# A decoder layer on eight cores: early gates through three buffers, the spatial norm on ScalarE, the additive term on GpSimd, gate tiles and one modulation row moved

## The chip, the cores and the metric

The kernel runs on all 8 cores of one Trainium2 chip, each core on half of one sequence (1024 tokens, and 128 tokens of halo ahead of them). The metric is device time in microseconds of the slowest core. The cores exchange nothing.

## The reference

One layer, in float32 at its boundary, matmuls in bf16 in the kernel:

```python
mod = silu(c) @ w_ada + b_ada; shift, scale, gate = split(mod, 3)
h = rms_norm(x, norm_g) * (1 + scale) + shift
z = h @ w_in                        # 2048 -> 5376
q, k, v, g_attn, u, v_s, g_sgu = split(z)
attn = sliding_window_sink_attention(q, k, v, sinks) * silu(g_attn)
# causal inside each 128-token chunk, one w_s for each of 8 channel groups
mixed = einsum(tril(w_s), layer_norm(v_s)) + b_s
sgu = u * mixed * silu(g_sgu)
y = concat(attn, sgu) @ w_out
x = x + gate * y
return rms_norm(x, final_g)
```

## The kernel before

TensorE's work is a fixed list of groups g, written out by hand, and everything else is hung on it. A group is 32 matmuls (16 steps kc of the inner dimension, two of 512 columns each) into one of two pairs of PSUM banks, `pr(g) = g % 2`. So group g+2 can only start when group g's pair is read out; `emptied(e, g)` is that wait.

- **Opening.** SyncE loads eight blocks of x. For each, ScalarE squares it, GpSimd forms the reciprocal root, VectorE scales it into `xn`, TensorE transposes it, and ScalarE and VectorE copy the halves into `hT`. After block 7 TensorE forms row 0 of the modulation, `scale_row(0)`, from the weight tile `sc0`, ScalarE copies it (`mod_row`), TensorE turns it into columns (`scale_cols`), and VectorE and ScalarE scale `hT`. Then come the partial sums of q and u in four quarters (`PARTS`), with the loads `q` and `u0` in quarters.
- **Groups 12 to 21** are u, k, v and the first three groups GA of the attention's gate. The shift is not yet added to h there; these three are kept as `raw` (`gate raw`, bf16), and corrected later. After group 21 the last shift tile, the row `SHM`, is copied by ScalarE (`mod_row(SHM, ...)`), turned into columns, and run through the weights as six rows, which give the row `COM` of corrections.
- **Groups 22 to 26** (GB0 to VS0) are the other five gate groups. ScalarE takes the tanh, VectorE computes (tanh+1)*value (`dve_ga`). One buffer `tnh` serves the three raw groups and the five new ones in turn: raw 0, 22, raw 1, 23, raw 2, 24.
- **Groups 27 to 34** (VS0 to GS0) are v_s, one group for each 128-token chunk. VectorE takes `bn_stats` (two) and `bn_aggr`, GpSimd adds EPS and raises to -1/2, and VectorE writes `vn` (L737).
- **Gate tiles.** The adaLN gate's four rows lie beside the groups in `GATE_AT = {28: 0, 30: 1, 31: 2, 34: 3}`: at kc 9 of such a group TensorE waits for the other pair of banks, runs 16 small matmuls into it, ScalarE copies them out (`mod_row(GTM + t, ...)`), and the next group's `begin` waits for that copy, as the banks are its own. Their weight tiles `g0` to `g3` are loaded by GpSimd's queue.
- **Groups 35 to 42** (GS0 to OUT0) are the spatial gate; after them come 16 output groups and the final norm.
- **Attention** runs in 32 units beside all this. `STEP_POS` puts step k at a group and a kc, 0.722 groups apart: step 7 at (28, kc 8), 8 at (29, 4), 9 at (29, 15), 11 at (31, 7), 12 at (32, 2), 15 at (34, 5), 16 at (35, 0). At step k TensorE does the values of unit k-3, the scores of k and the transposes of k-2. The scores of k wait until ScalarE has taken the exponentials of k-1 (`exps(k-1)`: four scalings of the unit before, four exponentials).
- **The additive term R** is rowsum * ln_b + sgu_b. `Wlow` and the row sums are formed by VectorE at group 32 (`W_AT`), go to DRAM and back as a broadcast, and VectorE makes R in eight operations in its iteration of group 37 (`R_AT`). ScalarE halves it there (`copy(R, R, 0.5)`), ahead of that group's tanh. R is needed from group 42 on.

Each engine runs its own program in order: one loop over g, in which its waits stand.

Of the kernel before, what the change touches and what calls it, by code (L numbers as in the profile page):

```python
# [33 lines left out]
GATE_AT = {28: 0, 30: 1, 31: 2, 34: 3}  # L34
# [4 lines left out]
W_AT, WT_AT, R_AT = 32, 33, 37  # L39
# [63 lines left out]
def build_nc():  # L103
# [87 lines left out]
    raw_a = arena("raw", 2048)  # L191
    raw = [part(R_a, 0, [T], BF16), part(R_a, 2048, [T], BF16), part(raw_a, 0, [T], BF16)]
# [145 lines left out]
    def emptied(e, g):  # L338
# [31 lines left out]
    with nc.Block() as block:  # L370

        @block.sync
        def _(e):
# [11 lines left out]
            for t in range(4):  # L385
                if t == 1:
                    e.wait_ge(pe_g, done(VS0 + 1))
                    e.dma_start(out=Wnat, in_=sw_d.rearrange("g t s -> t g s")).then_inc(d_w, 16)
                if t == 3:
                    e.wait_ge(dve_w, 8)  # L390
                    e.dma_start(out=rsum_d, in_=rsw).then_inc(d_rs, 16)
                    e.wait_ge(d_rs, 16)
                    e.dma_start(out=rsb.rearrange("p a b -> p (a b)"), in_=rsum_d.rearrange("t g -> (t g)").partition_broadcast(128)).then_inc(d_cst, 16)
                    e.wait_ge(pe_w, 1)
                    e.dma_start(out=sbb, in_=sb_d.partition_broadcast(128)).then_inc(d_cst, 16)
# [28 lines left out]
        def _(e):  # L424
# [76 lines left out]
            for b in range(NB):  # L501
# [15 lines left out]
            gate_sum(2)  # L517
            gate_sum(3)
# [45 lines left out]
        def _(e):  # L564
# [50 lines left out]
            mod_row(0, SC0 + 1, bank(6))  # L615
# [14 lines left out]
            for g in range(U4, GB0):  # L630
# [40 lines left out]
            tan = 0  # L671
            for g in range(GB0, OUT0):
                if g < GB0 + 3:
                    c = g - GB0
                    e.wait_ge(act_z, c + 1)
                    e.wait_ge(dve_ga, tan)
                    e.activation(out=tnh, in_=raw[c], func=AF.Tanh, scale=0.5).then_inc(act_t, 1)
                    tan += 1
                for k in steps(g, False):
                    if g not in GATE_AT and g != WT_AT or STEP_POS[k][1] <= 9:  # L680
# [723 lines left out]
```

## Time and profile before

| what | value |
|---|---|
| time, median of 3 | 566.83 us (565.09 to 566.95) |
| profiled execution | 566.0 us, its span on the slowest core 564.5 us |
| spans of the cores | 556.7 to 564.5 us |
| TensorE matmul busy | 495.3 us, 88% of the span |
| VectorE, ScalarE, GpSimd busy | 53%, 34%, 23% |
| DMA | 86.19 MB, mean 153 GB/s |
| chain that ended last | PE 63%, DVE 12%, DMA 10%, issue 6%, ACT 6% |

The granted clock of a stretch is a mean between 1.00 (2.4 GHz) and 0.50 (1.2 GHz). "Idle before" in a row is the time the engine stood still just before the instruction, with what released it. All times are from the span's start on core 0 unless another core is named.

### The profile page before, as it was taken

How to read it: one execution, taken by the hardware profiler on the slowest of the kernel's cores; microseconds unless marked ns; L12 is line 12 of the kernel's file. 1: busy time of each engine (PE TensorE's matmuls, PEld its weight loads, DVE VectorE, ACT ScalarE, POOL GpSimd, SP SyncE). 2: the span in 40 equal slices, each digit the busy share in tenths (PEclk: the TensorE clock that was granted, in tenths of full speed). 3: DMA queues.
4: the chain of work that ended last, by engine and by line, in shares of the span. 5: the costliest groups of instructions: out<-in, count | busy, mean ns of one | idle time of the engine just before them, and what ended most of it. 6: DMA issues, size and time to landing. Idle time of an engine off the chain costs nothing.

```text
span 564.5 us, 9438 instructions; the slowest of 8 cores (556.7 to 564.5 us)
## 1 busy us (share of the span) xinstructions
PE 495.3 (88%) x2951; PEld 236.8 (42%) x2951; DVE 300.2 (53%) x583; ACT 191.9 (34%) x542; POOL 129.0 (23%) x151
## 2 busy tenths in 40 slices
PE   1436999999999998978999977996998999999993
PEld 1323444444444743533434433342443444444442
DVE  1443056676521203554666775467577757855545
ACT  4662410012000105446535344355454255222222
POOL 5115000000210021100010200202002544566664
PEclk9999999999999997998999998998899999999998
DMA  8999999999999989999919698097994960564313
GB/s 234 273 247 161 158 161 159 159 158 190 160 162 156 163 132 158 141 162 162 146 23 138 89 160 155 3 149 137 158 171 87 234 188 2 224 224 149 150 75 149
DMA packets 58223, 86.19 MB, mean 153 GB/s; under 512 B 1680, under 2 KB 47920, under 8 KB 54976
## 3 DMA queue, kind: packets, MB, share of 16 engines
q0 software_dynamic: 51904, 55.61, 70.5%
q1 hardware_dynamic: 5968, 29.41, 15.1%
q10 hardware_dynamic: 304, 0.57, 0.3%
q8 instruction: 26, 0.43, 0.3%
q14 instruction: 21, 0.17, 0.1%
HBM read 132.74 MB, written 8.46 MB: 250 GB/s over the span
## 4 chain that ended last, share of the span: by engine, by line
PE 63%; DVE 12%; DMA 10%; issue 6%; ACT 6%; POOL 1%; DVEq 1%; ACTq 0%; SPq 0%; POOLq 0%
PE pp L1055 61%; DMA aT<-x 5%; DMA ring<-w_ada 5%; ACT late L668 3%; DVE pp L881 2%; ACT late L702 1%; DVE late L740 1%; DVE sb_nmax L889 1%; DVE aT L740 1%; ACT vn L580 1%; PE pp L1166 1%; DVE hTa L737 1%; DVE aT L737 1%; DVE raw L972 1%; DVE qT L737 1%
## 5 line engine op out<-in xcount | busy, mean ns | idle before, releaser
L1055 PE MATMUL pp<-hTa,ring 128*128 128x512 bf16 x736 | 166.6, 385 | 2.4 <-DVE hTa L737 2.4
L1055 PE MATMUL pp<-ring,aT 128*128 128x512 bf16 (+1 forms) x528 | 113.2, 373 | 1.0 <-DVE mrow L740 1.0
L1055 PEld LDWEIGHTS pp<-hTa,ring 128*128 128x128 bf16 x736 | 72.1, 99 | 89.1 <-issue 9.0
L1055 PEld LDWEIGHTS pp<-ring,aT 128*128 128x128 bf16 x528 | 50.8, 98 | 57.1 <-issue 1.9
L659 ACT ACTIVATE late<-late,sb_rden 128x128 bf16<-128x128 bf16 x128 | 40.9, 390 | 90.1 <-DVE sb_rden L896 90.1
L1055 PE MATMUL pp<-ring,hTa 128*128 128x512 bf16 x256 | 59.8, 386 | 0.3 <-ACT mrow L566 0.3
L668 ACT ACTIVATE late<-pp,sb_nmax 128x129 bf16<-128x129 f32 x128 | 45.5, 370 | 30.7 <-DVE sb_nmax L889 30.7
L553 POOL TENSOR_TENSOR hTa<-hTa 128x512 f32<-128x512 f32 x31 | 49.2, 1606 | 14.3 <-DMA hTa<-x 7.5
L1105 PE MATMUL pp<-sb_ident,aT 128*128 128x128 bf16 x128 | 14.9, 309 | 31.9 <-DVE aT L737 31.9
L718 ACT ACTIVATE cacta<-hTa 128x512 bf16<-128x512 f32 (+1 forms) x32 | 20.0, 624 | 56.0 <-POOL hTa L553 55.4
L731 DVE TENSOR_TENSOR hTa<-pp,gatea 128x512 f32<-128x512 f32 (+1 forms) x33 | 22.1, 671 | 28.9 <-PE pp L1055 27.0
L1055 PEld LDWEIGHTS pp<-ring,hTa 128*128 128x128 bf16 x256 | 24.5, 99 | 30.8 <-issue 5.7
L1055 PE MATMUL pp<-hTa,aT 128*128 128x512 bf16 x128 | 29.8, 379 | 0.9 <-DVE aT L740 0.6
L1105 PEld LDWEIGHTS pp<-sb_ident,aT 128*128 128x128 bf16 x128 | 13.0, 143 | 33.4 <-issue 33.4
L668 ACT ACTIVATION_READ_ACCUMULATOR late<-pp,sb_nmax 128x1 f32 x128 | 26.0, 203 | 0.0
L889 DVE TENSOR_REDUCE sb_nmax<-pp 128x4 f32<-128x516 f32 x32 | 22.3, 696 | 6.0 <-DVE pp L734 5.7
L737 DVE TENSOR_SCALAR aT<-aT,sb_rstd 128x2048 bf16<-128x2048 f32 x8 | 10.3, 1286 | 28.5 <-POOL sb_rstd L469 28.5
L881 DVE COPY_PREDICATED pp<-sb_mcur,pp 128x512 f32<-128x512 uint32 x32 | 21.8, 681 | 5.5 <-PE pp L1055 5.1
L740 DVE SCALAR_TENSOR_TENSOR qT<-pp,qT 128x512 f32<-128x512 f32 (+1 forms) x24 | 16.6, 691 | 14.3 <-PE pp L1055 12.5
L740 DVE SCALAR_TENSOR_TENSOR hTa<-hTa,sb_frs 128x2048 f32<-128x2048 f32 (+1 forms) x8 | 21.3, 2660 | 3.6 <-POOL sb_frs L539 2.8
L503 POOL TENSOR_SCALAR raw<-raw 128x1 f32<-128x1 f32 x8 | 1.5, 188 | 93.7 <-DVE raw L974 93.7
L430 POOL DMA_DIRECT2D ring<-w_ada x9 | 10.2, 1135 | 49.7 <-PE pp L1055 49.2
(166 smaller groups left out, 572.3 us busy)
## 6 DMA issues: line engine op xcount, KB each, us to landing
ring<-w_ada POOLq DMA_DIRECT2D x9, 2048.0 KB, 36.5
ring<-w_in POOLq DMA_DIRECT2D x5, 2048.0 KB, 19.7
aT<-x SPq DMA_DIRECT2D x8, 1024.0 KB, 10.0
ring<-w_out POOLq DMA_DIRECT2D x4, 2048.0 KB, 25.4
hTa<-x SPq DMA_DIRECT2D x8, 1024.0 KB, 5.3
y<-hTa SPq DMA_DIRECT2D x7, 1024.0 KB, 4.2
vn<-w_ada POOLq DMA_DIRECT2D x3, 2048.0 KB, 30.7
ring<-w_in POOLq DMA_DIRECT2D x4, 1024.0 KB, 45.3
```

What stands on the lines that cost most here:

```text
L430: e.dma_start(out=out, in_=src_of[name]).then_inc(d_ring[slot], 16)
L553: e.tensor_tensor(out=xd[b % 3][:, sl(bt, 512)], in0=xd[b % 3][:, sl(bt, 512)], in1=tmp[n % 2], op=ALU.add).then_inc(pool_a, 1)
L659: e.activation(out=P[:, (i - 1) % 3, k, 0:128], in_=P[:, (i - 1) % 3, k, 0:128], func=AF.Copy, scale=rden[:, (i - 1) % 3, k:k + 1]).then_i ...
L668: e.activation(out=P[:, i % 3, k, 0:129], in_=SC[:, k, 0:129], func=AF.Exp, bias=nmax[:, i % 3, k:k + 1], accum_out=den[:, i % 3, k:k + 1] ...
L718: e.activation(out=sqo[:, 0:o.stop - o.start], in_=xd[b % 3][:, o], func=AF.Square, accum_out=fss[:, b, bt:bt + 1]).then_inc(act_fs, 1)
L731: return e.tensor_tensor(out=out, in0=in0, in1=in1, op=op)
L737: return e.tensor_scalar(out=out, in0=in0, scalar1=s1, scalar2=s2, op0=op0, op1=op1)
L740: return e.scalar_tensor_tensor(out=out, in0=in0, scalar=s, in1=in1, op0=op0, op1=op1)
L881: e.copy_predicated(out=SC[:, :, 0:128], mask=mcur_b, data=SC[:, :, 128:256]).then_inc(dve_cp, 1)
L889: e.tensor_reduce(out=nmax[:, i % 3], in_=SC[:, :, 0:129], axis=AX.X, op=ALU.max, negate=True).then_inc(dve_max, 1)
L1055: return e.matmul(out, lhsT=lhs, rhs=rhs, start=start, stop=stop)
L1105: t = e.transpose(out=pair_bf(b % 2)[:, c, :], in_=xn[b % 2][:, sl(c)], identity=ident)
```

## The change

1. **Opening.** `scale_row(0)` and the ScalarE copy of it move from after block 7 to after block 6's transposes. `scale_cols(0)` stays.
2. **Shift row.** ScalarE's `mod_row(SHM, ...)` goes ahead of the copy of `raw[2]`.
3. **Early gates.** The three raw groups get three float32 buffers (`traw`), and ScalarE takes their tanhs in one run, VectorE their products in one run, ahead of the loop over g.
4. **Spatial norm.** GpSimd also forms -mean*rstd (two more small operations for each chunk), and ScalarE writes `vn` as Identity with scale and bias. In ScalarE's loop this stands ahead of the gate row's copy of the same group.
5. **Exponentials.** In a group with a gate row (and in 33) the exponentials of a step are taken ahead of the row's copy only if the step's kc is at most 4 (9 before).
6. **Gate tiles.** Row 1 moves from group 30 to 29; rows stand at kc 10. Loads `g2`, `gs0`, `g3` are issued after chunks 0, 1, 3 (1, 3, 4 before).
7. **Additive term.** R is formed by two GpSimd operations over 128x1024, between `gate_sum(2)` and `gate_sum(3)`; ScalarE halves it at group 39. SyncE's transfers for it stand after all four gate rows' transfers. `Wlow` comes after the statistics of group 32.

```diff
-GATE_AT = {28: 0, 30: 1, 31: 2, 34: 3}
+GATE_AT = {28: 0, 29: 1, 31: 2, 34: 3}
+ROW_KC = 10
-W_AT, WT_AT, R_AT = 32, 33, 37
+W_AT, WT_AT, R_AT = 32, 33, 39
+    traw = [tnh, part(mrow_a, 0, [1024], F32), part(late_a, 2048, [1024], F32)]
...
         elif g < VS0:
-            e.wait_ge(dve_ga, GA_DONE[g])
+            e.wait_ge(dve_ga, g - GB0 + 4)
         elif g < GS0:
-            e.wait_ge(dve_ln, g - VS0 + 1)
+            e.wait_ge(act_ln, g - VS0 + 1)
...
+                e.tensor_scalar(out=nmean[:, b:b + 1], in0=lnst[:, b, 12:13], scalar1=-1.0, scalar2=0.0,
+                                op0=ALU.mult, op1=ALU.add).then_inc(pool_e, 1)
+                e.wait_ge(pool_e, 2 * b + 2)
                 e.tensor_tensor(out=lnst[:, b, 15:16], in0=lnst[:, b, 14:15], in1=mhalf, op=ALU.pow).then_inc(pool_ln, 1)
+                e.wait_ge(pool_ln, 2 * b + 1)
+                e.tensor_tensor(out=nmr[:, b:b + 1], in0=nmean[:, b:b + 1], in1=lnst[:, b, 15:16], op=ALU.mult).then_inc(pool_ln, 1)
...
             gate_sum(2)
+            e.wait_ge(d_cst, 32)
+            e.tensor_tensor(out=R, in0=rsg, in1=lbT.unsqueeze(2).broadcast_to([128, 8, 128]), op=ALU.mult).then_inc(pool_r, 1)
+            e.wait_ge(pool_r, 1)
+            e.tensor_tensor(out=R, in0=R, in1=sbb, op=ALU.add).then_inc(pool_r, 1)
             gate_sum(3)
...
@@ ScalarE @@
+                if b == 6:
+                    mod_row(0, SC0 + 1, bank(6))
-            mod_row(0, SC0 + 1, bank(6))
...
             mod_row(SHM, SH0 + 4, bank(6))
+            e.wait_ge(pe_g, done(GA0 + 2))
+            copy(raw[2], pair(pr(GA0 + 2))).then_inc(act_ra, 1)
...
+            for c in range(3):
+                e.wait_ge(act_z, c + 1)
+                e.activation(out=traw[c], in_=raw[c], func=AF.Tanh, scale=0.5).then_inc(act_t, 1)
...
+                if VS0 <= g < GS0:
+                    b = g - VS0
+                    e.wait_ge(pool_ln, 2 * b + 2)
+                    e.activation(out=vn[:, b], in_=pair(pr(g)), func=AF.Identity, bias=nmr[:, b:b + 1],
+                                 scale=lnst[:, b, 15:16]).then_inc(act_ln, 1)
                 if g == R_AT:
-                    e.wait_ge(dve_r, 8)
+                    e.wait_ge(pool_r, 2)
                     copy(R, R, 0.5).then_inc(act_r, 1)
                 if g in GATE_AT:
                     t = GATE_AT[g]
                     mod_row(GTM + t, GT0 + t + 1, bank(2 * (1 - pr(g))))
                     for k in steps(g, False):
-                        if STEP_POS[k][1] > 9:
+                        if STEP_POS[k][1] > ROW_KC - 6:
                             exps(k)
...
@@ VectorE @@
-                    e.wait_ge(pool_ln, b + 1)
-                    ts(vn[:, b], pair(pr(g)), lnst[:, b, 12:13], lnst[:, b, 15:16], ALU.subtract, ALU.mult).then_inc(dve_ln, 1)
...
@@ TensorE @@
-            e.wait_ge(dve_su, 4)
-            scale_row(0)
+                if b == 6:
+                    e.wait_ge(dve_su, 4)
+                    scale_row(0)
             scale_cols(0)
...
-                if g in GATE_AT and kc == 9:
+                if g in GATE_AT and kc == ROW_KC:
```

## Rows read from the trace of the kernel before

**Rows 1.** Cores: span, and mean granted clock of TensorE.
```profile
core 0: 564.5 us, clock 0.974
...
core 5: 562.9 us, clock 0.978
```

**Rows 2.** Timeline of PE, opening: start, length, instruction, [idle before].
```profile
45.85 1.86 PE L1105 MATMUL pp<-sb_ident,aT 128*128 128x128 bf16 x16 [2.20 <-DVE aT L737]
...
47.64 1.90 PE L1055 MATMUL pp<-ring,cacta 128*32 128x512 bf16 x16
...
50.39 1.84 PE L1055 MATMUL pp<-sb_sel,mrow 128*128 128x1 f32 x8 [0.86 <-ACT mrow L566]
...
116.27 1.89 PE L1055 MATMUL pp<-hTa,aT 128*128 128x512 bf16 x8
```

**Rows 3.** DMA issued at 1.93 and at 53.86: KB, us to landing.
```profile
ring<-w_ada POOLq DMA_DIRECT2D x1, 2048.0 KB, 40.9
...
aT<-w_in POOLq DMA_DIRECT2D x1, 512.0 KB, 59.6
```

**Rows 4.** Timeline around the shift row.
```profile
212.97 1.06 PE L1055 MATMUL pp<-vn,cacta 128*32 128x512 bf16 x16
...
215.96 1.02 ACT L566 ACTIVATE raw<-pp 128x1024 bf16<-128x1024 f32 x1 [14.98 <-PE pp L1055]
...
217.61 1.32 PE L1055 MATMUL pp<-sb_sel,mrow 128*128 128x4 f32 x8 [1.75 <-ACT mrow L566]
```

**Rows 5.** Timeline of groups 23 to 25, the early gates.
```profile
247.38 0.40 PE L1055 MATMUL pp<-kdupa,qT 64*128 64x256 bf16 x4 [2.70 <-ACT late L668]
...
250.73 1.23 DVE L740 SCALAR_TENSOR_TENSOR aT<-late,raw 128x1024 bf16<-128x1024 f32 x1 [1.25 <-ACT late L677]
...
255.45 0.39 PE L1055 MATMUL pp<-kdupa,qT 64*128 64x256 bf16 x4 [2.39 <-ACT late L668]
```

**Rows 6.** Timeline, end of group 28 and its chunk's norm.
```profile
289.52 2.76 PE L1055 MATMUL pp<-ring,hTa 128*128 128x512 bf16 x12
...
292.39 1.30 DVE L972 BATCH_NORM_STATS2 raw<-pp 128x6 f32<-128x512 f32 x2 [1.30 <-PE pp L1055]
...
294.50 0.55 POOL L506 TENSOR_TENSOR raw<-raw,sb_mhalf 128x1 f32<-128x1 f32 x1
295.16 1.34 DVE L737 TENSOR_SCALAR vn<-pp,raw 128x1024 bf16<-128x1024 f32 x1 [1.16 <-POOL raw L506]
...
296.69 1.28 ACT L659 ACTIVATE late<-late,sb_rden 128x128 bf16<-128x128 bf16 x4 [4.38 <-DVE sb_rden L896]
```

**Rows 7.** Chain that ended last, a unit's exponentials.
```profile
299.66 1.52 ACT late L668 x8
```

**Rows 8.** Stretches: length, busy time by engine, granted clock, DMA share, GB/s.
```profile
213.00:227.00 14.00, 11.41 (x130) 5.76 (x129) 5.09 (x13) 7.35 (x7) 2.61 (x3) 0.76 1.23 151
...
286.30:365.30 79.00, 69.50 (x437) 29.60 (x437) 50.22 (x119) 31.07 (x126) 11.51 (x21) 0.96 0.68 101
388.00:403.00 15.00, 10.75 (x52) 4.31 (x51) 9.63 (x19) 6.60 (x25) 1.16 (x1) 0.77 1.10 188
```

**Rows 9.** Timeline, the gate row of group 34: core 0, then core 5.
```profile
351.69 1.90 PE L1055 MATMUL pp<-ring,cacta 128*32 128x512 bf16 x16 [3.53 <-DMA ring<-w_ada]
...
351.48 0.40 PE L1055 MATMUL pp<-ring,cacta 128*32 128x512 bf16 x4 [1.39 <-DMA ring<-w_ada]
```

**Rows 10.** Timeline, the additive term and what follows it.
```profile
385.31 1.06 ACT L566 ACTIVATE R<-R 128x1024 f32<-128x1024 f32 x1 [2.17 <-DVE R L740]
...
393.06 0.64 PE L1055 MATMUL pp<-late,sb_V 128*64 128x256 bf16 x4 [4.25 <-DVE late L731]
```

**Rows 11.** Timeline, GpSimd and VectorE side by side and apart.
```profile
388.71 1.28 DVE L740 SCALAR_TENSOR_TENSOR aT<-aT,sb_ub,late 128x1024 bf16<-128x1024 bf16 x1
...
435.44 1.90 POOL L527 TENSOR_TENSOR aT<-mrow,aT 128x896 bf16<-128x896 f32 x1
436.76 1.67 DVE L740 SCALAR_TENSOR_TENSOR aT<-aT,sb_ub,late 128x1024 bf16<-128x1024 bf16 x1
```

More of the change, by code:

```diff
@@ L385, in _ @@
             for t in range(4):
[L386 to L387 removed]
+                if t == 2:
                     e.dma_start(out=Wnat, in_=sw_d.rearrange("g t s -> t g s")).then_inc(d_w, 16)
[L389 to L395, printed above, removed]
                 e.wait_ge(act_mr, GTM + t + 1)
                 e.dma_start(out=gsum_d[:, sl(t, 512)], in_=modrow[0:128:32, t % 2]).then_inc(d_gr[t % 2], 16)
[L398 removed]
+            e.wait_ge(dve_w, 8)
+            e.dma_start(out=rsum_d, in_=rsw).then_inc(d_rs, 16)
+            e.wait_ge(d_rs, 16)
+            e.dma_start(out=rsb.rearrange("p a b -> p (a b)"), in_=rsum_d.rearrange("t g -> (t g)").partition_broadcast(128)).then_inc(d_cst, 16)
+            e.wait_ge(pe_w, 1)
+            e.dma_start(out=sbb, in_=sb_d.partition_broadcast(128)).then_inc(d_cst, 16)
+            e.wait_ge(pool_r, 2)
             e.wait_ge(d_gs, 64)
@@ L642, in _ @@
                         copy(kdup[64 * half:64 * half + 64, 0, 0:128], bank(2 * pr(V0), 0, 128, p=(0, 64))).then_inc(act_k, 1)
-                if g in (GA0, GA0 + 2):
+                if g == GA0:
                     e.wait_ge(pe_g, done(g))
-                    copy(raw[g - GA0], pair(pr(g))).then_inc(act_ra, 1)
+                    copy(raw[0], pair(pr(g))).then_inc(act_ra, 1)
             mod_row(SHM, SH0 + 4, bank(6))
+            e.wait_ge(pe_g, done(GA0 + 2))
+            copy(raw[2], pair(pr(GA0 + 2))).then_inc(act_ra, 1)
             for c in range(2, 16, 3):
@@ L669, in exps @@
                                  bias=nmax[:, i % 3, k:k + 1], accum_out=den[:, i % 3, k:k + 1]).then_inc(act_e, 1)
-            tan = 0
+            tan = 3
             for g in range(GB0, OUT0):
[L673 to L678, printed above, removed]
                 for k in steps(g, False):
-                    if g not in GATE_AT and g != WT_AT or STEP_POS[k][1] <= 9:
+                    if g not in GATE_AT and g != WT_AT or STEP_POS[k][1] <= ROW_KC - 6:
                         exps(k)
@@ L937, in mix_add @@
                 m.then_inc(dve_mx, 1)
-            tan = 0
+            for c in range(3):
+                e.wait_ge(act_t, c + 1)
+                stt(aT[:, c], traw[c], 1.0, raw[c], ALU.add, ALU.mult).then_inc(dve_ga, 1)
+            tan = 3
             for g in range(GB0, OUT0):
-                if g < GB0 + 3:
-                    c = g - GB0
-                    tan += 1
-                    e.wait_ge(act_t, tan)
-                    stt(aT[:, c], tnh, 1.0, raw[c], ALU.add, ALU.mult).then_inc(dve_ga, 1)
                 for k in steps(g, False):
@@ L948, in _ @@
                         attend(k)
-                if g == W_AT:
-                    e.wait_ge(d_w, 16)
-                    for c in range(8):
-                        e.scalar_tensor_tensor(out=Wlow[:, c], in0=Wnat[:, c], scalar=1.0, in1=mcur, op0=ALU.mult, op1=ALU.mult,
-                                               accum_out=rsw[:, c:c + 1]).then_inc(dve_w, 1)
-                if g == R_AT:
-                    e.wait_ge(d_cst, 32)
-                    for c in range(8):
-                        stt(R[:, c], rsg[:, c], lbT[:, c:c + 1], sbb[:, c], ALU.mult, ALU.add).then_inc(dve_r, 1)
                 if g in MIX_AT:
@@ L974, in _ @@
                     e.bn_aggr(out=lnst[:, b, 12:14], in_=lnst[:, b, 0:12]).then_inc(dve_ag, 1)
-                    e.wait_ge(pool_ln, b + 1)
-                    ts(vn[:, b], pair(pr(g)), lnst[:, b, 12:13], lnst[:, b, 15:16], ALU.subtract, ALU.mult).then_inc(dve_ln, 1)
+                    if g == W_AT:
+                        e.wait_ge(d_w, 16)
+                        for c in range(8):
+                            e.scalar_tensor_tensor(out=Wlow[:, c], in0=Wnat[:, c], scalar=1.0, in1=mcur, op0=ALU.mult, op1=ALU.mult,
+                                                   accum_out=rsw[:, c:c + 1]).then_inc(dve_w, 1)
                 else:
@@ L1210, in beside @@
                         attend(k)
-                if g == WT_AT and kc == 9:
+                if g == WT_AT and kc == ROW_KC:
                     emptied(e, g - 1)
```

23 lines of the change are left out of this document (11 added, 12 removed).

## The prediction, made before the changed kernel had run

> **What bounds the kernel now.** I read the page first: TensorE is busy 88% of the span and holds 63% of the chain that ended last, so only what makes TensorE wait, or what lowers its clock, can move the time. Then the waits of TensorE, to see where those waits are: few, and each with another cause. Then the timeline around each, and the stretches for the granted clock. The reader should see four places. The opening, where transposes, row 0 and its columns follow each other [rows 2]. The shift row, where TensorE waits 1.75 us for a copy that stands behind another copy [rows 4]. The early gates, where the scores wait 2.70 and 2.39 us for exponentials that stand behind raw tanhs [rows 5]. And the additive term, 4.25 us [rows 10], around which the granted clock was 0.77 [rows 8]. The stage that the change touches most, groups 28 to 35, is good now: 9.5 us idle in 79, clock 0.96 [rows 8], of which 3.53 is one late tile [rows 9]. The slowest core has that wait in full; core 5, whose span is 1.6 us shorter [rows 1], has only 1.39 us of it [rows 9].
>
> **Opening: -2.65.** Row 0 goes into the gap of 2.20 us before block 7's transposes, and it takes 1.90 [rows 2]. Its tile landed at 1.93 + 40.9 = 42.8 [rows 3], and block 6's transposes end at 43.65, so it does not wait. The columns then start where block 7's transposes end, 47.71, and not at 50.39 [rows 2]: 2.68 us, of which I count 2.65. What is late next? The weight queue, which does not get faster. The nearest use is the third quarter of u0: landed at 53.86 + 59.6 = 113.5 [rows 3], used at 116.27 [rows 2], so 2.8 us of room for 2.65 taken. Just enough; bound from the other side 0.
>
> **Shift row: -1.8, and -2.1 of clock.** The last shift tile's matmuls end at 214.03, but ScalarE copies the row only after raw 2 (215.96 to 216.98), and the columns start at 217.61 after 1.75 us [rows 4]. With the row copied first they start as group 21 ends, near 215.8. The raw copy is then 1.75 us ahead of who needs it (the shift's additions). In this stretch the clock was 0.76 [rows 8], that is 0.24 x 14 = 3.4 us lost, some 2.6 of it under matmuls. Half of the idle time before it goes, so I count 0.5 left; bounds 0 and 2.6.
>
> **Early gates: -2.6, and -0.9 of clock.** Before the first scores VectorE did raw 0, 22, raw 1 with a tanh between each. Now three products in a row (3 x 1.15), tanh of 22 and its product: 5.85 us against 6.05, so -0.2. Behind the first exponentials, raw 2's tanh and product are gone, and the second step's chain is shorter by the stretch from one product to the end of the next, 1.25 idle + 1.23 [rows 5] = 2.48: the wait of 2.39 goes. The 2.70 one stays. Half of the clock's drop after them (1.9 us in 21 matmuls) I count as gone.
>
> **The norm on ScalarE: the cost.** It takes 1.34 us and a wait of 1.16 [rows 6] off VectorE for each of 8 chunks, but VectorE does not hold TensorE here. What it holds is ScalarE's order. In iteration g of its loop ScalarE now normalises group g, and only then copies the gate row of group g. The norm can only start when group g has ended; the copy must be done before group g+1 begins. Before, the copy came at once, and group 29 began as 28 ended. Now TensorE stands from the end of each of groups 28, 29, 31 and 34 for this chain: 0.11 from the last matmul to the statistics; 295.16 - 292.39 = 2.77 from there to the point where VectorE could start the norm, with the statistics, the aggregate and GpSimd's two operations in it [rows 6]; 0.45 for GpSimd's two new ones (bounds 0 and 1.1, twice the power's 0.55 [rows 6]); 1.02 for 128x1024 out of PSUM on ScalarE [rows 4]; 0.6 for the row's copy, half that size and a fixed part; 0.15 to TensorE: 5.1 us. Queued behind it on ScalarE are the exponentials of steps 7, 11 and 15 (kc 8, 7 and 5, all above the new limit of 4): 1.28 [rows 6] + 1.52 [rows 7] + 0.1 = 2.9 us after the copy, and the next step's scores wait for them. A matmul is 2.76 / 12 = 0.23 [rows 6], at best 0.214. So:
>
> - end of 28: 5.1; step 8 after 10 matmuls: 0.4
> - end of 29: 5.1, in which step 9's 1.1 us of work lies: 4.0
> - end of 31: 5.1; step 12 after 6 matmuls: 1.2
> - group 33: 1.0 for norm 5 and the weights' transposes, late by one attention step on VectorE
> - end of 34: 5.1; step 16 after 2 matmuls: 2.1
>
> Sum 24.0. The 9.5 us of now go [rows 8], the late tile's 3.53 [rows 9] among them: g3 is still issued behind row 2, but gs0 no longer lies right ahead of it in the queue, and row 3 is wanted later by the first three waits above. That is +14.5 on core 0. On core 5 only 1.39 of that wait is there to win: 2.1 more. Clock: this stretch loses 0.04 x 79 = 3.2 us now, 2.9 under matmuls. After the 4.25 us wait the clock was 0.77 over 15 us [rows 8], and 3.0 us were lost under matmuls. Four waits near 5 us cost 1.9, 2.2, 0.7 (six matmuls, then a wait anyway) and 2.0: 6.8, so +3.9. Core 5's clock is 0.004 higher over the span [rows 1], near 2 us with fewer drops; there I count 1.5 more. Bounds of the four: 0 and 12.
>
> **Additive term: -3.3, and -3.0 of clock.** VectorE's R kept ScalarE waiting 2.17 and the halving took 1.06 [rows 10]: the tanh of group 37 and all behind it come 3.2 us earlier. 4.25 - 3.3 leaves a wait of 1 us, after which I expect no drop. On GpSimd R is two operations; 896 elements took 1.90 [rows 11], so 2.15 each, 4.3 in all, upper bound 6. It lies behind SyncE's transfers and ahead of the w loads, which go out some 9 us later and are wanted only eight groups on. If that cover went, each us would be paid by the first output group. The halving now lies ahead of the tanh of group 39, which waits for that group's end anyway: 0, and 1.06 if that cover is gone.
>
> **Sum.** Core 0: -2.65 - 1.8 - 2.1 - 2.6 - 0.9 + 14.5 + 3.9 - 3.3 - 3.0 = +2.05, 564.5 to 566.5. Core 5: 2.05 + 2.1 + 1.5 = +5.7, 562.9 to 568.6, and it is then the slowest. Around the span lie 566.0 - 564.5 = 1.5 us: 570.1 against the profiled 566.0. The median of the runs shown is 566.83, 0.8 above the profiled execution, so half of that on top: 570.5.
>
> **Rivals.** About 0.5% is what a measurement of this kernel can tell from no change: 564.0 and 569.7 are the bounds.
> 1. *The clock holds.* The other side: if the four waits do not lower the clock, 6.8 us fall away: 563.7. It decides from 6.5 us on. For it: the wait of 2.70 us was followed by no drop [rows 5]. Against: 4.25 was [rows 8, 10], and these are longer. 0.14.
> 2. *The copies are not held up* (my reading of ScalarE's order is wrong): 5.1 x 3 + 4.0 + 3.7 of steps and 6.8 of clock go, 541. Nothing in the rows is for it. 0.04.
> 3. *No late core.* Which core starts late is chance; if all stand like core 0, 566.5 + 1.5 = 568.0. 0.14.
> 4. *The weight queue takes the opening back:* TensorE waits at u0's third quarter, whose room is 2.8: 573.1. 0.10.
> 5. *GpSimd holds VectorE.* VectorE's product took 1.67 beside a GpSimd operation and 1.28 alone [rows 11]. Two long GpSimd operations could each hold such a product: up to 4.3 on VectorE, of which its slack takes half: 572.7. 0.08. The Trainium skill, SBUF — State Buffer, section Who interferes with whom, says that a VectorE instruction with two SBUF inputs and a GpSimd instruction that reads SBUF exclude each other for the whole instruction; by that rule the later of the two stands still, and the row agrees in sign (0.39 us longer).
> 6. *The clock falls for longer* after each wait, the upper bound of 12: 575.7. 0.10.
>
> The forecast itself, 568 to 573, has 0.40.
>
> **The numbers.** Slower by over 0.5% (above 569.7): 0.24 of the forecast, and rivals 4, 5, 6: 0.52. Within: 0.16, rival 3, and half of rival 1: 0.37. Faster: the rest of rival 1, and rival 2: 0.11. The range takes in rivals 1 and 6: 563 to 577.
>
> **What would show it.** In the profile after: TensorE's columns of row 0 right behind block 7's transposes; no 1.75 at the shift row; one wait of 2.5 and not two before group 25; four idle stretches of 4 to 5 us at the starts of groups 29, 30, 32 and 35, released by ScalarE's copy into mrow, with exponentials right behind; a lower clock than 0.96 in this stage; no wait for g3; at most 1 us where 4.25 stood. Wrong would make it: a ScalarE that gets to the copy before the group's end, a clock that stays, or waits of GpSimd in its two R operations.

## The result and the profile after

The changed kernel took 575.41 us (median of 4, 575.02 to 576.66) beside 565.96 for the kernel before (median of 4, 564.73 to 566.95) on the same chip: a ratio of 1.0172, 95% interval 1.0142 to 1.0202, 9.5 us slower. The forecast was 3.7 us slower: the sign and the range of 563 to 577 held, the size did not. The time lies outside 568 to 573, which the forecast itself was given, and close to the number of rival 6 (575.7), but it is made up differently, as the last sections show. One run below, e1, had four cores at a clock of 0.92 beside 0.97 on the others, so nothing is compared with its time.

Cores of the changed kernel: span and clock. Core 0 of [rows 1] and the slowest one.

```profile
core 0: 572.2 us, clock 0.965
...
core 6: 573.5 us, clock 0.965
```

The mean span rose by 12.3 us (559.9 to 572.2), the slowest by 9.0. Core 6 had been the fastest (556.7).

The opening on core 0, start, length, [idle before], answering to [rows 2]: row 0 lies between two blocks' transposes, its columns follow block 7 at once, and u0's third quarter is waited for. The row names VectorE as what ended that wait of 1.09 us, but the load, the last line (issued at 51.35), landed near 115.7 (51.35 + 64.4), and the matmul began 0.35 us later. Each of the nine waits at u0's quarters, on five cores, ended 0.34 or 0.35 us after its landing.

```profile
43.83 1.90 PE L1058 MATMUL pp<-ring,cacta 128*32 128x512 bf16 x16 [0.18 <-DMA ring<-w_ada]
45.85 1.87 PE L1108 MATMUL pp<-sb_ident,aT 128*128 128x128 bf16 x16
47.52 1.15 PE L1058 MATMUL pp<-sb_sel,mrow 128*128 128x1 f32 x8
50.66 0.38 PE L1058 MATMUL pp<-hTa,ring 128*128 128x512 bf16 x1 [1.99 <-DVE hTa L748]
...
116.06 1.89 PE L1058 MATMUL pp<-hTa,aT 128*128 128x512 bf16 x8 [1.09 <-DVE gatea L751]
```
```profile
aT<-w_in POOLq DMA_DIRECT2D x1, 512.0 KB, 64.4
```

The shift row and the first scores on core 0, answering to [rows 4, 5]: the 1.75 us are gone, the wait of 2.70 is 2.25, the second of 2.39 is gone.

```profile
214.00 0.60 ACT L572 ACTIVATE mrow<-pp 128x512 f32<-128x512 f32 x1 [13.23 <-PE pp L1058]
215.48 0.95 PE L1058 MATMUL pp<-sb_sel,mrow 128*128 128x4 f32 x8
...
242.10 0.39 PE L1058 MATMUL pp<-kdupa,qT 64*128 64x256 bf16 x4 [2.25 <-ACT late L680]
...
249.36 0.39 PE L1058 MATMUL pp<-kdupa,qT 64*128 64x256 bf16 x4
```

End of group 28 on core 6, answering to [rows 6]. Read it from the last line up: TensorE stood 5.31 us for ScalarE's copy of the gate row; the copy stood behind the norm, that behind four small GpSimd operations, those behind the statistics.

```profile
285.88 1.30 DVE L972 BATCH_NORM_STATS2 raw<-pp 128x6 f32<-128x512 f32 x2 [2.42 <-PE pp L1058]
...
288.97 0.19 POOL L508 TENSOR_TENSOR sb_nmr<-sb_nmean,raw 128x1 f32<-128x1 f32 x1
289.25 1.20 ACT L697 ACTIVATE vn<-pp,sb_nmr,raw 128x1024 bf16<-128x1024 f32 x1 [7.04 <-POOL sb_nmr L508]
290.36 0.59 ACT L572 ACTIVATE mrow<-pp 128x512 f32<-128x512 f32 x1
290.84 1.27 ACT L671 ACTIVATE late<-late,sb_rden 128x128 bf16<-128x128 bf16 x4
...
291.09 1.44 PE L1058 MATMUL pp<-ring,hTa 128*128 128x512 bf16 x3 [5.31 <-ACT mrow L572]
```

The same wait and TensorE's others for that copy, core 6, each with the matmuls behind it, and the scores behind the last one. No scores waited at steps 8 and 12. Then the two stretches from step 7 of the attention to step 16 and from there to the first output group (columns as [rows 8]).

```profile
291.09 3.86 PE L1058 MATMUL pp<-ring,hTa 128*128 128x512 bf16 x10 [5.31 <-ACT mrow L572]
...
307.09 7.41 PE L1058 MATMUL pp<-ring,hTa 128*128 128x512 bf16 x24 [4.33 <-ACT mrow L572]
331.52 2.72 PE L1058 MATMUL pp<-ring,hTa 128*128 128x512 bf16 x6 [5.31 <-ACT mrow L572]
...
366.56 1.01 PE L1058 MATMUL pp<-hTa,ring 128*128 128x512 bf16 x2 [5.30 <-ACT mrow L572]
369.11 0.61 PE L1058 MATMUL pp<-kdupa,qT 64*128 64x256 bf16 x4 [0.98 <-ACT late L680]
```
```profile
280.13:369.11 88.98, 65.51 (x391) 26.36 (x389) 37.55 (x101) 36.59 (x121) 12.94 (x34) 0.89 0.61 85
369.11:443.77 74.66, 68.37 (x390) 30.30 (x391) 49.59 (x99) 38.82 (x141) 13.76 (x11) 0.98 0.90 139
```

The additive term on core 6, answering to [rows 10, 11]: GpSimd's two operations, a product of VectorE beside them (2.62) and the next one alone (1.28), and two of the waits that are left where 4.25 us stood once. The last two lines are from core 5, where the product came only after the second operation had run 2.13 us: that operation took 2.36 us there.

```profile
382.23 2.71 POOL L521 TENSOR_TENSOR R<-gatea,sb_cst 128x1024 f32<-128x1024 f32 x1
...
383.41 2.62 DVE L751 SCALAR_TENSOR_TENSOR aT<-aT,sb_ub,late 128x1024 bf16<-128x1024 bf16 x1
385.09 3.16 POOL L523 TENSOR_TENSOR R<-R,gatea 128x1024 f32<-128x1024 f32 x1
...
391.91 1.28 DVE L751 SCALAR_TENSOR_TENSOR aT<-aT,sb_ub,late 128x1024 bf16<-128x1024 bf16 x1
...
403.43 0.41 PE L1058 MATMUL pp<-late,sb_V 128*64 128x256 bf16 x4 [1.09 <-DVE late L742]
...
423.17 0.41 PE L1058 MATMUL pp<-late,sb_V 128*64 128x256 bf16 x4 [1.31 <-DVE late L742]
```
```profile
379.40 2.36 POOL L523 TENSOR_TENSOR R<-R,gatea 128x1024 f32<-128x1024 f32 x1
...
381.53 1.32 DVE L751 SCALAR_TENSOR_TENSOR aT<-aT,sb_ub,late 128x1024 bf16<-128x1024 bf16 x1
```

**One table.** The core's program was cut at four events that each kernel has: the first partial sum, the six rows after the shift, scores of step 7, scores of step 16, first output group. Each cell is TensorE's idle time + its matmul busy time (us), mean of eight cores, worked out from the stretches. The matmuls of a stage are the same in all kernels, so busy time above the lowest in a column is time lost to the clock. What follows the last event took 129.7 us before and 129.9 after.

| kernel | to the shift | to step 7 | to step 16 | to first output |
|---|---|---|---|---|
| before | 4.2 + 161.8 | 4.1 + 61.3 | 6.4 + 61.1 | 7.9 + 68.8 |
| changed | 3.7 + 161.8 | 3.1 + 58.5 | 23.6 + 65.6 | 6.0 + 68.3 |
| e1b: copy first | 3.0 + 161.5 | 3.0 + 58.5 | 20.4 + 63.2 | 5.2 + 68.9 |
| e2: copy and exponentials first | 3.3 + 161.9 | 2.7 + 58.5 | 3.6 + 58.8 | 5.9 + 66.5 |
| e3: norm on VectorE | 3.1 + 162.0 | 2.7 + 58.3 | 5.4 + 60.3 | 6.2 + 66.7 |
| e4: opening undone | 2.5 + 161.7 | 2.7 + 59.1 | 23.6 + 65.9 | 5.9 + 68.3 |
| e5: term on VectorE | 3.6 + 161.7 | 2.9 + 58.3 | 23.7 + 65.5 | 6.9 + 70.5 |
| e6: 1/8 of the halving | 2.9 + 161.9 | 2.8 + 59.1 | 23.5 + 65.5 | 5.5 + 68.4 |
| e7: term's GpSimd work 1/8 | 3.6 + 161.8 | 2.7 + 58.0 | 23.6 + 65.4 | 5.1 + 68.3 |
| e8: front parts on before | 3.5 + 162.0 | 2.7 + 58.9 | 6.5 + 61.3 | 8.1 + 68.8 |
| e9: norm alone on before | 4.1 + 161.8 | 4.4 + 61.3 | 26.7 + 67.3 | 7.0 + 70.3 |
| e10: e2, halving on GpSimd | 3.4 + 162.0 | 3.8 + 59.0 | 3.6 + 58.9 | 5.1 + 66.5 |
| e11: row 3 held only | 3.0 + 161.7 | 2.7 + 58.7 | 9.4 + 59.7 | 5.9 + 68.3 |
| e12: two loads swapped | 3.5 + 161.2 | 2.7 + 58.7 | 23.6 + 65.5 | 6.1 + 68.3 |
| e13: e10, two loads swapped | 2.6 + 161.6 | 2.7 + 58.7 | 3.6 + 58.9 | 5.6 + 66.9 |
| e14: term alone on before | 4.2 + 162.0 | 3.9 + 61.2 | 5.2 + 60.9 | 7.1 + 66.6 |

By their intervals e4, e5, e6, e7 and e12 are not apart from the changed kernel (1.0142 to 1.0202). What they show rests on this table. Where kernels share a stage it repeats well: the last column is 74.2 to 74.4 us long in the changed kernel, e4, e11 and e12.

### The profile page after: what moved, and what is told of

Same layout as the page of the kernel before. It is cut to its first block, busy times and chain, and to the rows that moved or that the text cites. A ratio compares the mean times of both kernels' runs of the same rounds, so it can differ in the third digit from the quotient of the medians.

```text
span 573.5 us, 9451 instructions; the slowest of 8 cores (570.3 to 573.5 us)
## 1 busy us (share of the span) xinstructions
PE 495.4 (86%) x2951; PEld 235.3 (41%) x2951; DVE 290.4 (51%) x567; ACT 200.3 (35%) x550; POOL 139.5 (24%) x169
## 3 DMA queue, kind: packets, MB, share of 16 engines
q0 software_dynamic: 51904, 55.61, 70.3%
## 4 chain that ended last, share of the span: by engine, by line
PE 59%; DMA 13%; DVE 10%; issue 8%; ACT 6%; POOL 2%; DVEq 0%; ACTq 0%; POOLq 0%; SPq 0%; another core or an unknown queue 0%
PE pp L1058 58%; DMA aT<-w_in 8%; DMA aT<-x 5%; ACT late L680 2%; DVE pp L892 1%; DVE raw L972 1%; ACT late L713 1%; DVE late L751 1%; DVE sb_nmax L900 1%; DVE aT L751 1%; PE pp L1170 1%; ACT vn L586 1%; DVE aT L748 1%; POOL raw L506 1%; DVE late L742 0%
## 5 line engine op out<-in xcount | busy, mean ns | idle before, releaser
L1058 PE MATMUL pp<-hTa,ring 128*128 128x512 bf16 x736 | 169.2, 389 | 8.4 <-ACT mrow L572 5.3
L1058 PE MATMUL pp<-ring,hTa 128*128 128x512 bf16 x256 | 63.3, 402 | 14.9 <-ACT mrow L572 14.9
L1058 PEld LDWEIGHTS pp<-ring,hTa 128*128 128x128 bf16 x256 | 25.1, 102 | 47.1 <-issue 23.7
L729 ACT ACTIVATE cacta<-hTa 128x512 bf16<-128x512 f32 (+1 forms) x32 | 20.0, 624 | 59.1 <-POOL hTa L559 58.6
L572 ACT ACTIVATE mrow<-pp 128x512 f32<-128x512 f32 x10 | 5.9, 591 | 55.9 <-PE pp L1058 55.9
L748 DVE TENSOR_SCALAR aT<-aT,sb_rstd 128x2048 bf16<-128x2048 f32 x8 | 10.3, 1286 | 28.5 <-POOL sb_rstd L467 26.7
```

Source lines behind the costliest of these rows:

```text
L729: e.activation(out=sqo[:, 0:o.stop - o.start], in_=xd[b % 3][:, o], func=AF.Square, accum_out=fss[:, b, bt:bt + 1]).then_inc(act_fs, 1)
L748: return e.tensor_scalar(out=out, in0=in0, scalar1=s1, scalar2=s2, op0=op0, op1=op1)
L1058: return e.matmul(out, lhsT=lhs, rhs=rhs, start=start, stop=stop)
```

## The experiments

**The order on ScalarE (e1, e1b, e2).** e1 takes the gate row's copy ahead of the norm and leaves the exponentials behind it; e2 takes both ahead.

```diff
@@ e2, ScalarE; in e1 the last two lines stay behind the norm @@
+                if g in GATE_AT:
+                    t = GATE_AT[g]
+                    mod_row(GTM + t, GT0 + t + 1, bank(2 * (1 - pr(g))))
+                    for k in steps(g, False):
+                        if STEP_POS[k][1] > ROW_KC - 6: exps(k)
                 if VS0 <= g < GS0:
...
-                if g in GATE_AT:
...
```

> The changed kernel with one thing moved: in ScalarE's loop the gate row's copy stands ahead of the chunk's norm; the deferred exponentials (steps 7, 11, 15) stay behind the norm. Theory A (ScalarE's order is the cost): the four stretches of 4.3 to 5.3 us at the starts of groups 29, 30, 32 and 35 vanish, but steps 8, 12 and 16 now wait for exponentials that end some 7.2 us after the group's end: waits of 4.7, 5.5 and 6.3, and 0.9 at step 10. So 17 us of waits in place of 22: 570 to 573. Rival B (the norm on ScalarE costs by itself, by its length of 1.2 us for each chunk or by the lower clock, and not by its place): no change, 575. Rival C (only the copy's place matters): 548 to 552.

589.49 us; the four cores at the higher clock had spans of 563.9 to 566.7.

> The changed kernel with the gate row's copy alone ahead of the norm, the deferred exponentials still behind it; the first run of it had four cores at a lower clock. On the four others its spans were 563.9 to 566.7. So 567.5 to 568.5 for the slowest core: between the changed kernel (575.4) and the one with the exponentials ahead as well (548.1), 7 us from the copies and 20 from the exponentials. Rival: had the undisturbed cores been slowed by the others, 552 to 560, most of the gain from the copies alone. Decides at 564.

569.50 us (ratio to before 1.0067, 1.0043 to 1.0091). Core 3 of it: TensorE no longer stands at the group's start but at the scores, behind the exponentials, which still wait for the norm.

```profile
284.62 1.21 ACT L700 ACTIVATE vn<-pp,sb_nmr,raw 128x1024 bf16<-128x1024 f32 x1 [4.98 <-POOL sb_nmr L508]
285.72 1.26 ACT L671 ACTIVATE late<-late,sb_rden 128x128 bf16<-128x128 bf16 x4
...
288.52 0.61 PE L1059 MATMUL pp<-kdupa,qT 64*128 64x256 bf16 x4 [4.88 <-ACT late L680]
```

There are three of these (4.88, 5.74, 6.59), at the scores of steps 8, 12 and 16; behind the copy of group 29, which has no such exponentials, 0.87 is left. So freeing the copy alone moves the wait, as theory A had it (4.7, 5.5, 6.3 and 0.9).

> The changed kernel with the gate row's copy and the deferred exponentials both ahead of the chunk's norm; the norm stays on ScalarE. Theory A: all four stretches and the waits of the next steps go (some 22 us), and with them the four stretches at the lower clock (6 us or more); what is left is near 1 us at group 33. 546 to 551, faster than the kernel before. Rival B: 573 to 576.

548.11 us, ratio 0.9675 (0.9637 to 0.9714), 27 us below the changed kernel. Its stretch from step 7 to 16 on core 6 ran at full clock:

```profile
280.35:342.85 62.50, 58.97 (x390) 25.41 (x389) 37.04 (x100) 35.35 (x120) 11.42 (x29) 1.00 0.79 117
```

**The norm back on VectorE (e3)**, the first line out of ScalarE's program, the second into VectorE's.

```diff
-                    e.activation(out=vn[:, b], in_=pair(pr(g)), func=AF.Identity, bias=nmr[:, b:b + 1], scale=lnst[:, b, 15:16])
+                    ts(vn[:, b], pair(pr(g)), lnst[:, b, 12:13], lnst[:, b, 15:16], ALU.subtract, ALU.mult)
```

> The changed kernel with the spatial norm back on VectorE as it was before; all else stays changed. Theory A: the row's copy follows its matmuls at once, so the four waits go as in the run with copy and exponentials first; VectorE has 2.5 us more for each chunk, which costs up to 3 us of waits at group 33 and at the gate rows: 549 to 554. It tells what the norm's move is worth by itself, against the run with copy and exponentials first: Theory A says 0 to 3 us in its favour. Rival B says that this one is far faster than that one.

551.74 us, ratio 0.9744 (0.9698 to 0.9789). Without the norm's place in ScalarE's order the rest of the change gains 14 us on the kernel before; with the norm on ScalarE behind the urgent work (e2) it is 18. The two intervals just touch; by mean spans e2 is 3.1 us ahead (543.2 against 546.3).

**The norm alone on the kernel before (e9)**, ahead of the copy as in the change; gate rows and the exponentials' limit as before.

```diff
+                if VS0 <= g < GS0:
+                    e.wait_ge(pool_ln, 2 * b + 2)
+                    e.activation(out=vn[:, b], in_=pair(pr(g)), func=AF.Identity, bias=nmr[:, b:b + 1], scale=lnst[:, b, 15:16])
                 if g in GATE_AT:
                     t = GATE_AT[g]
                     mod_row(GTM + t, GT0 + t + 1, bank(2 * (1 - pr(g))))
```

> The kernel before with the spatial norm on ScalarE alone, standing ahead of the gate row's copy in ScalarE's loop as in the change; gate rows at 28, 30, 31 and 34 at kc 9, and the exponentials' limit stay, so that no exponentials wait behind the norm. Held copies as the cause: four waits of 5.1 to 5.3 us, 20.8, and a clock loss of 5.5 (in the change 4.5 up to step 16 and 1.8 behind it), less 1 us of waits that they cover: 558.5 (a core before without the wait for g3) + 25.3 + 1.5 = 585. Rival: the moved gate tiles and the exponentials behind the copy make a good part of the loss, and the norm alone costs less: 573 to 580. Decides at 582.

591.58 us, ratio 1.0455 (1.0427 to 1.0482): this one edit costs 25.7 us, more than expected. Core 3 has the same four waits (and 3.29 us before the weights' transposes of group 33, 1.49 in the changed kernel):

```profile
297.83 3.65 PE L1064 MATMUL pp<-ring,hTa 128*128 128x512 bf16 x10 [5.29 <-ACT mrow L572]
323.17 5.92 PE L1064 MATMUL pp<-ring,hTa 128*128 128x512 bf16 x16 [5.97 <-ACT mrow L572]
339.92 2.72 PE L1064 MATMUL pp<-ring,hTa 128*128 128x512 bf16 x6 [5.31 <-ACT mrow L572]
...
380.05 1.01 PE L1064 MATMUL pp<-hTa,ring 128*128 128x512 bf16 x2 [5.29 <-ACT mrow L572]
```

The idle time to step 16 is 3.1 us more than in the changed kernel (on core 3 against core 6 1.6 of it at the second wait, 1.8 at group 33). The changed kernel's gate tiles and exponentials' limit differ; which of the two spared it that was not tried.

**One held copy (e11):** e2, but the norm first in group 34.

```diff
+                if g == 34:
+                    e.activation(out=vn[:, b], in_=pair(pr(g)), func=AF.Identity, bias=nmr[:, b:b + 1], scale=lnst[:, b, 15:16])
                 if g in GATE_AT:
...
-                if VS0 <= g < GS0:
+                if VS0 <= g < GS0 and g != 34:
```

> The kernel with the gate row's copy and the exponentials ahead of the norm, except in group 34, where the norm stands first as in the change. Held copies as the cause, each with its own clock loss: one wait of 5.3 us, 1.0 at the scores behind it, and 1.8 us of clock in the stage that follows step 16 (its clock 0.97 instead of 1.00): 548.1 + 7.5 = 555.6 to 556.2. Rival: a single wait among groups at full clock lowers nothing, and it takes several in a row: 548.1 + 6.0 = 554, with the clock of that stage at 1.00. Decides at 554.9, and by the clock.

553.87 us, ratio 0.9793 (0.9769 to 0.9817). By the time alone this is the rival's number; the clock decides for the other: the stage after step 16, which no other edit touches, has 68.3 us of busy time, as in the changed kernel, against 66.5 in e2. Core 3:

```profile
345.57 1.01 PE L1063 MATMUL pp<-hTa,ring 128*128 128x512 bf16 x2 [5.29 <-ACT mrow L572]
348.13 0.61 PE L1063 MATMUL pp<-kdupa,qT 64*128 64x256 bf16 x4 [0.98 <-ACT late L680]
```
```profile
348.13:423.35 75.22, 68.73 (x390) 30.38 (x391) 49.81 (x99) 38.82 (x141) 12.91 (x11) 0.97 0.88 141
```

Over the two stages e11 is 5.8 + 0.9 + 1.8 = 8.5 us above e2, and its mean span is 7.3 above (550.5 against 543.2); by the ratios of the slowest cores it is 6.7. In e2 the part behind the first output group happened to be 0.9 us longer (130.7 against 129.7).

**The opening (e4, e8, e12, e13).** e4 undoes it in the changed kernel; e8 puts the three front parts on the kernel before; e12 swaps loads in the changed kernel.

```diff
@@ e4 @@
-                if b == 6:
-                    e.wait_ge(dve_su, 4)
-                    scale_row(0)
+            e.wait_ge(dve_su, 4)
+            scale_row(0)
@@ e12 @@
-                if j in (1, 2):
-                    load("sc%d" % (j + 1))
                 load_quarter("u0", j)
+                if j in (1, 2):
+                    load("sc%d" % (j + 1))
```

> The changed kernel with modulation row 0 back behind x's last block. Theory as predicted: 2.65 us slower. Rival D (the weight queue and the lower clock after the longer idle stretch take the opening's gain back; the trace has waits of 1.1 us at u0's quarters and a clock of 0.62 and 0.69 between 50 and 60 us): 0 to 1.5 us slower, and the first matmul of the partial sums near 54.5 with no wait for u0.

578.69 us, ratio 1.0215 (1.0183 to 1.0248): by the ratios 2.4 us above the changed kernel, by mean spans 2.1 (574.3 against 572.2), so nearer to the 2.65 than to the rival's 0 to 1.5. The rival's signs came all the same: no core waits at u0's quarters, and the idle time up to the shift is 1.2 us less.

> The kernel before with three parts of the change alone: row 0 ahead of x's last block, the shift row's copy ahead of raw 2, three tanh buffers for the early gates. The forecast's terms for these sum to 2.65 + 3.9 + 3.5 = 10.05 us: 566.0 - 10.05 = 555.9. Rival: in the traces step 7 of the attention came 7.6 us earlier, mean over the cores, with u0's quarters waited for: 558.4. Rival: the later stages give part back, since each of the weight tiles g3 and w0 is issued on its old trigger or arrives no earlier: 560 to 562. Decides at 557.2 and 559.5.

557.61 us, ratio 0.9828 (0.9802 to 0.9853), 9.7 us faster by the ratio; but the mean span fell by 7.3 (559.9 to 552.6) and step 7 came 7.7 us earlier. The time lies just on the rival's side of 557.2; measured against the kernel before it in the same set of runs, the slowest core fits the forecast's 10.05, and the mean fits the rival's 7.6.

> The changed kernel with two weight loads swapped in GpSimd's queue: u0's second quarter ahead of the tile sc2 and its third ahead of sc3. If the weight queue takes back part of the opening's gain (TensorE stood 0.4 to 1.1 us at u0's quarters on five of eight cores, 1.2 us more idle time over the front than without the opening), this idle time falls from 3.7 to 2.5 us, mean over the cores, and the time by about 1: 574.4. Rival: it is the clock in the first partial sums (0.62 on the slowest cores' stretch 50 to 55) that takes it back, and the queue's waits only move to the tiles sc2 and sc3, which are wanted right behind: 575.4. Decides by the idle time, at 3.1.

575.25 us, ratio 1.0174 (1.0139 to 1.0208): no difference. Idle time 3.5 us where 3.1 was to decide. The landings explain it. The swapped quarters land earlier (the third at 101.3 where it was 115.2, mean of cores), and their waits, 0.6 us in the mean, are gone. But the first quarter, which the swap leaves alone, still lands at 67.5 and is now waited for on six cores, as here on core 1, and the last shift tile on four: together 0.6 us more. The queue's waits moved.

```profile
67.36 1.89 PE L1058 MATMUL pp<-hTa,aT 128*128 128x512 bf16 x8 [1.14 <-DMA aT<-w_in]
```

> The kernel with the copy and the exponentials ahead of the norm and R's halving on GpSimd (545.9), with the two weight loads swapped as in the run before. If the queue theory holds, 1 us less: 544.9. Rival: no difference, 545.9; or sc3 late, 547. Decides at 545.4, within what a measurement can tell, so by the front's idle time (3.4 us now) as well.

547.42 us, ratio 0.9669 (0.9637 to 0.9701) beside 0.9648 without the swap: no difference; the idle time fell from 3.4 to 2.6 here, with waits at the first quarter on three cores only. What the swap is worth in time the pair does not tell.

**The additive term (e5, e6, e7, e10, e14).** e5 puts it back on VectorE at group 37; e6 halves one of its eight parts and leaves seven unhalved; e7 has GpSimd form one of the eight parts and leaves out the rest; e10 is e2 with the halving on GpSimd; e14 is the part alone on the kernel before.

```diff
@@ e5, VectorE, with R_AT = 37 @@
+                if g == R_AT:
+                    for c in range(8):
+                        stt(R[:, c], rsg[:, c], lbT[:, c:c + 1], sbb[:, c], ALU.mult, ALU.add).then_inc(dve_r, 1)
@@ e6, ScalarE @@
-                    copy(R, R, 0.5)
+                    copy(R[:, 0:1], R[:, 0:1], 0.5)
@@ e10, GpSimd @@
+            e.tensor_scalar(out=R, in0=R, scalar1=0.5, scalar2=0.0, op0=ALU.mult, op1=ALU.add)
```

> The changed kernel with the additive term back on VectorE in its iteration of group 37 (eight operations) and its halving on ScalarE at 37; the transfers for it and everything else stay. The forecast's two terms for this part were 3.3 us and 3.0 us of clock: by them 575.4 + 6.3 = 581.7. Rival: in the traces the stage from group 35 to the first output group became only 3.7 us shorter with the part, so undoing it costs 3.7: 579.1. If GpSimd's two long operations cost elsewhere what they save, 575.4. Decides at 580.4 and 577.2.

578.79 us, ratio 1.0208 (1.0185 to 1.023). The stage after step 16 is 3.2 us longer than in the changed kernel, 0.9 of it idle and 2.2 clock: near the rival's 3.7, not the forecast's 6.3.

> The changed kernel, in which ScalarE halves only the first of the eight channel groups of R at group 39 (the other seven are left unhalved, so this leaves out 7/8 of a 1.06 us operation). The forecast counted the halving at nothing, since the tanh of 39 behind it waits for the group's end anyway: 575.4. Rival, from the trace after: the halving ran just ahead of a late tanh, whose products ended a wait of TensorE of 1.3 us: 574.1 or a little less, with the wait gone and the clock's drop smaller. Decides at 574.8.

574.59 us, ratio 1.0127 (1.0099 to 1.0155); mean span 1.3 less, but 0.8 of that is idle time up to the shift, which this edit does not touch. The stage is 0.4 us shorter. The halving is not free, but it is small.

> The changed kernel, in which GpSimd's two operations on R cover one of the eight channel groups, so 5.9 us of GpSimd become about 0.8 (the other seven parts of R are not formed). If GpSimd held VectorE (one product took 2.62 us beside it against 1.28 alone, 1.34 more), the waits of TensorE at groups 38 to 41, 2.6 us in all, shrink by 1.3 or more: 573.9 or less. Rival: these waits come from the cadence of ScalarE's tanh and VectorE's products and attention steps, which need some 7.2 us a group by themselves, and one late product is caught up: 575.0 to 575.8. Decides at 574.7.

573.95 us, ratio 1.0122 (1.0089 to 1.0154). The stage is 0.9 us shorter, and the product that took 2.62 takes 1.28 (core 6):

```profile
380.40 1.28 DVE L751 SCALAR_TENSOR_TENSOR aT<-aT,sb_ub,late 128x1024 bf16<-128x1024 bf16 x1
```

> The kernel with the gate row's copy and the exponentials ahead of the norm, and R's halving as a third GpSimd operation right behind the other two, so that ScalarE has none of it. With 7/8 of the halving left out of the changed kernel the stage behind step 16 became 0.4 us shorter and the time 0.8 to 2.5 lower: 548.1 - 0.8 = 547.3. Rival: the third long GpSimd operation holds VectorE as the first did, and w0's loads wait 2 to 3 us more behind it: 548.1 to 550. Decides at 548.

545.89 us, ratio 0.9648 (0.9622 to 0.9674), the lowest median here, though not apart from e2 by its interval, and the mean span is the same (543.1 against 543.2). The stage behind step 16 is 0.8 us shorter. The halving took GpSimd 1.04 us.

> The kernel before with the additive term's part alone: R by two GpSimd operations behind the third gate sum, halved by ScalarE at group 39, its transfers behind the four gate rows'. The forecast's two terms: 3.3 + 3.0 = 6.3 us, 559.7. Theory from the runs: idle time falls by 1.9 (the late tanhs of groups 36 to 41 and GpSimd's operations keep the rest), and the clock's whole 2.3 comes, since no held copy stands ahead of the stage: 4.2 in the stage behind step 16, 561.8. Rival: 3.2 as between the changed kernel and the one with the term back on VectorE, where 1.8 us of clock stayed lost in both: 562.8; decides by the stage's busy time, 66.5 against 68.3.

559.08 us, ratio 0.9883 (0.9844 to 0.9921), 6.6 us faster by the ratio. The stage is 2.9 us shorter in the mean, 0.8 idle and 2.1 clock: its whole clock loss comes back, as no held copy stands ahead of it. More came from a place that the forecast had not joined to this edit: no core waits for g3 any more (idle time to step 16 6.4 to 5.2, and 8.6 to 5.1 on core 0). The two broadcasts of 512 KB had stood right ahead of row 3; now they come behind it. The mean span fell by only 3.0 us (559.9 to 556.9), as the part behind the first output group took 131.0 us instead of 129.7; what made it longer was not found.

## Why the prediction was wrong in size, point by point

| term | forecast | measured, mean of cores |
|---|---|---|
| opening | -2.65 | -2.9 at the first partial sum, -1.6 after u0's third quarter |
| shift row, idle | -1.8 | -1.75 |
| front clock | -3.0 | -2.8 |
| early gates, idle | -2.6 | -1.1 (core 0: -2.5) |
| four held copies less the idle time of before | +14.5 | +17.2 (core 0: +14.8) |
| their clock | +3.9 | +6.4 |
| term, idle | -3.3 | -1.9 |
| term, clock | -3.0 | -2.3 |

The forecast column adds to the +2.05 of core 0. The measured column adds to 12.1; the mean span rose by 12.3. Three steps failed by their size, the clock after the held copies (2.5 us), the additive term (2.1) and the opening's cover (1.1). The other large gaps in the table lie between core 0 and the mean.

**Right.** The place and size of the waits: 5.1, 4.0, 5.1, 5.1 were forecast and 5.31, 4.33, 5.31, 5.30 came; 24.0 us of idle time in all and 23.6 came. That the sums agree so well is in part luck: the four held copies cost 20.3 instead of 19.3 on core 6, while of the 3.7 forecast at the scores of steps 8, 12 and 16 only 0.98 came, at step 16. At the lower clock the ten matmuls ahead of step 8 took 3.86 us, not 2.3, and hid the exponentials. e1b, e2, e9 and e11 show the cause from both sides. The shift row, the early gates on core 0 and the front's clock were right too.

**Wrong: the clock after the held copies.** The step "four waits near 5 us cost 1.9, 2.2, 0.7 and 2.0: 6.8, so +3.9" was mis-sized. With e2 as the kernel that loses nothing, they cost 65.6 - 58.8 = 6.8 us up to step 16 and 68.3 - 66.5 = 1.8 behind it, 8.6 in all; and what stood to be won was 61.1 - 58.8 = 2.2 (from unrounded cells), not 2.9. So +6.4: 2.5 short. Cut further at the scores of each step, the four waits cost 1.9, 2.1, 1.9 and 2.6 us, mean of cores. The first two are as forecast. The third had been put at 0.7, "six matmuls, then a wait anyway", but that wait at step 12 did not come, and the slow matmuls went on behind it. The fourth drop lies in the next stage, where it eats most of the term's own clock gain; e11 and e14 show that apart. Rival 6 had the direction, its bound of 12 was too high, and that its 575.7 lies so near the result is luck.

**Wrong: the additive term, -3.3 and -3.0.** I took ScalarE's 3.2 us off a wait of 4.25 as if nothing else were near it. Three small things kept 1.4 us of idle time: GpSimd's operations took 5.05 us on five cores and 5.87 on three, not 4.3, and held one product of VectorE for 1.34 on core 6, 0.9 in the mean of the cores (rival 5; e7: 0.9 us in the stage); the halving still ran just ahead of a late tanh (e6: 0.4); and under the one long wait lay several short ones, 0.45 to 1.31, where VectorE's products and attention step follow each tanh. The clock came back by 2.3, not 3.0. The Trainium skill, SBUF — State Buffer, section Who interferes with whom, has the two engines' shared port as an exclusive lock. The trace agrees: the product began at 383.41, GpSimd's operation ended at 384.94, and the product, 1.28 us long by itself, ended 1.09 us after that, at 386.03, just as in [rows 11] (437.34 and 438.43). GpSimd's second operation, behind that product, took 3.16 us, and 2.36 where no product stood ahead of it (core 5). VectorE's copy in PSUM beside the second operation took 0.67.

**Wrong: the opening's cover.** "Just enough" room of 2.8 us for 2.65 was not enough: 3.7 us of idle time lie ahead of the shift against 2.5 in e4, 0.8 of the 1.2 more as waits for u0's quarters, 0.2 at the last shift tile: rival 4 in part. The step that failed took the third quarter's landing at 113.5 as fixed. It was issued 2.4 us earlier and yet landed 0.5 later (114.7 to 115.2, mean of cores; 113.5 to 115.7 on core 0), so that on core 0 most of the 2.8 us of room went to the later landing. On core 0 nothing of the gain was left at the third quarter (116.27 before, 116.06 after), and there the clock was 0.62 and 0.69 from 50 to 60 us where it had been 1.00. So the loads' landings set these waits, and e12 moved them with the loads; why an earlier issue brings no earlier landing stays open.

**Core by core.** Core 0 was forecast at +2.05 and got +7.7, 2.6 of the difference in the front and 3.2 in the term's stage, where the fourth clock drop fell; core 5 was forecast at +5.7 and got +7.4, and it was not the slowest, as had been forecast. The early gates show what reading only two cores left out: the second wait of 2.39 was so long on three cores and 0.70 on others, as on core 3, so the mean gained 1.1 and not 2.6. The held copies cover waits that only some cores had, so the cores draw together: core 6, whose front came only 4.2 us earlier instead of 10.05 and which had no late tile to win, got +16.8 and ended last. The g3 wait was rightly counted as gone, but for the wrong reason in part: e14 shows that the additive term's part alone removes it; of that part only the moved broadcasts touch what runs beside the tile's load.

## What to carry to other kernels

In an engine's program, an operation that can only start when a group has ended belongs behind everything that the next group waits for: the same norm on the same engine cost 26 us ahead of a copy (e9) and gained 3 to 4 us behind it (e2 against e3). Count every item behind the late one, since freeing the first (the copy) only hands the wait to the second (the exponentials). And price the clock after a wait by a kernel or stage that has none, across the stage's border too: a gain and a loss in neighbouring stages that draw on the same lost clock do not add.

## What the runs showed of the hardware beyond this

- A single wait of 5.29 us, with a shorter one right behind, in stages otherwise at clock 1.00 cost 0.9 + 1.8 us of busy time (e11), nearly half of the idle time itself, 5.8.
- GpSimd took 2.36 us for a float32 tensor-tensor operation over 128x1024 with nothing ahead of it, 2.7 with one operand a column spread over 128 elements, and 3.16 behind a VectorE product, but 1.04 for a tensor-scalar one of the same size (e10). ScalarE's norm out of PSUM took 1.20 us, with scale and bias from two columns, where a plain copy of that size takes 1.02 [rows 4].
- With two 512 KB broadcasts on another queue beside it, a 2 MB weight tile was waited for on four cores, up to 3.53 us [rows 9]; with them behind it in time no core waited for it (e14).
